# Weight slots of 2 KB, a residual reload split along the merge, a spread normalisation and a divided last tile in an eight-core decoder step

## What was changed

Weights get 18 slots of 1,024 columns, and each block is loaded in pieces of 1,024 columns, so a user waits for its piece and a slot comes free by itself. Four more gate/up blocks are loaded at the start. The residual reload is four DMAs per tile, each tied to one merged column block. After the first half's output projection the normalisation writes are given later priorities, and its scale is kept in a buffer of its own. The last tile is divided into 216 and 128 columns: on the last 128 the gain is applied per channel block before the sum of squares is complete, the last block's square goes straight to TensorE, and two wide multiplications replace eight. In attention the query of the dilation-1 group is stored in the order residue modulo 4 first, as in the dilation-4 group, so the score blocks, the numerator and the denominator sum of a range are in that order. The recurrence's mask is one 128-column block that is broadcast. Some cost estimates of the scheduler are changed.

```diff
-    wp = P.pool("w", [nc.alloc_sbuf_tensor(f"wr{i}", [128, 3072], BF16) for i in range(6)])
+    wp = P.pool("w", [nc.alloc_sbuf_tensor(f"wr{i}", [128, 1024], BF16) for i in range(18)])
...
+    class Wt:
+        def __init__(self, src, ncols, lead, after):
+            self.parts = []
+            for k in range(0, ncols, 1024):
+                n = min(1024, ncols - k)
+                b = wp.new()
+                P.dma(POOL, lambda e, b=b, k=k, n=n: e.dma_start(out=b.t[:, 0:n], in_=src[:, k:k + n]), reads=list(after),
+                      writes=[b.d], lane="w", lead=lead - 0.001 * k)
+                self.parts.append(b)
...
+    for j in range(6, 10):
+        w_first.append(wload(w_gu[0][j], 2048, after=[w_first[j - 3].p(8)]))
...
     def reload(half):
+        k = 0
         for ti in HALF[half]:
             n = TW[ti]
-            P.dma(SP, lambda e, ti=ti, n=n: e.dma_start(out=xr[:, ti * XW:ti * XW + 8 * n], in_=xd[ti, :, 0:8 * n]), reads=dxd[ti], writes=dx[ti], lane="in")
+            for q in range(4):
+                P.dma(SP, lambda e, ti=ti, n=n, q=q: e.dma_start(out=xr[:, ti * XW + 2 * q * n:ti * XW + 2 * (q + 1) * n],
+                                                                 in_=xd[ti, :, 2 * q * n:2 * (q + 1) * n]),
+                      reads=dxd[ti] + [dmT[half][0][k // 2]], writes=dx[ti][2 * q:2 * q + 2], lane="in")
+                k += 1
...
+    def to_h_later(ti, pb, gcol):
+        n = TW[ti]
+        rs = rstd(pb, n, 1024.0, [], RS(ti))
+        for c in range(8):
+            stt(lambda c=c: ht[:, c, TOFF[ti]:TOFF[ti] + n], lambda c=c: xc(ti, c), gcol[:, c:c + 1], lambda: rs.t[:, 0:n], ALU.mult, ALU.mult,
+                [dx[ti][c], rs.d, dvec], [dh[ti][c]], lead=-(3000.0 + 1500.0 * (ti * 8 + c)))
...
-                        to_h(ti, pb, gf2)
+                        (to_h_later if half == 0 else to_h)(ti, pb, gf2)
...
         si, ti = tiles[2]
+        n1 = TW[ti] - NE
...
+        for c0, n in ((0, n1), (n1, NE)):
...
+            P.flex({ACT: lambda e, v=v, g=g: e.activation(out=v(), in_=v(), func=AF.Copy, scale=g)}, reads=[dd[dp], dvec], writes=[dd[dp]])
+        end_last(ti, c0, n, dd, pb)
...
+    def end_last(ti, c0, n, dd, pb):
+        rs = rstd(pb, n, 1024.0, [])
...
+            tt(lambda q=q: yv[:, q * 4 * n:(q + 1) * 4 * n].rearrange("p (c n) -> p c n", c=4), lambda q=q: x3[:, 4 * q:4 * q + 4, c0:c0 + n],
+               lambda: rs.t[:, 0:n].unsqueeze(1).to_broadcast([128, 4, n]), ALU.mult, dd[4 * q:4 * q + 4] + [rs.d], [dq])
...
     def att_range(s, R, q4, k4, v4, q1, k1, v1, v16, P16):
...
-        tt(nsn, nsn, v16n, ALU.add, [ns.d] + P16.ds, [ns.d], engs=(DVE,))
...
+        tt(lambda: ria(ns.t), lambda: ria(ns.t), lambda: P16.t.rearrange("p (a r l) -> p r l a", a=4, r=4)[:, :, 32 * R:32 * R + 32, :],
+           ALU.add, [ns.d] + P16.ds, [ns.d], engs=(DVE,), xtra={DVE: 610.0})
...
         for r in range(16):
-            mm(lambda r=r: num.t[:, r:512:16], lambda r=r: v16.t[:, r * 128:(r + 1) * 128], lambda r=r: P16.t[:, r * 128 + 32 * R:r * 128 + 32 * R + 32],
+            mm(lambda r=r: num.t[:, (r % 4) * 128 + r // 4:(r % 4) * 128 + r // 4 + 125:4], lambda r=r: v16.t[:, r * 128:(r + 1) * 128], lambda r=r: P16.t[:, r * 128 + 32 * R:r * 128 + 32 * R + 32],
...
-                mm(lambda r=r: num.t[:, r:512:4], lambda i4=i4: v4.t[:, i4 * 128:(i4 + 1) * 128], lambda r=r: b4.t[:, r * 128:(r + 1) * 128],
+                mm(lambda r=r: num.t[:, r * 128:(r + 1) * 128], lambda i4=i4: v4.t[:, i4 * 128:(i4 + 1) * 128], lambda r=r: b4.t[:, r * 128:(r + 1) * 128],
```

More of the change, by code:

```diff
@@ L89, in __init__ @@
         self.bf = False
+        self.one = False
         self.ap = False
@@ L114, in call @@
                 self.bf = all(x.dtype == BF16 for x in aps)
+                self.one = name in ("tensor_copy", "tensor_scalar") and all(str(x.space) != "PSUM" for x in aps)
             return self
@@ L141, in op_cost @@
         else:
-            p.occ = 75 + p.n * (0.52 if p.bf else 1.04)
+            p.occ = 75 + p.n * (0.52 if p.bf or p.one else 1.04)
         p.lat = 90.0
@@ L188, in _add @@
         costs = {e: op_cost(e, f) for e, f in alts.items()}
+        for e in (xtra or {}):
+            if e in costs:
+                costs[e].occ += xtra[e]
         vbs = []
@@ L598 @@
 RAW = (0, 1, 2)
+NE = 128
 def build_nc():
     nc = bass.Bass("TRN2", target_bir_lowering=False)
-    P = Prog(nc, {"w": 10, "in": 10, "out": 16, "spill": 8, "a": 4, "bulk": 10})
+    P = Prog(nc, {"w": 18, "in": 10, "out": 16, "spill": 8, "a": 4, "bulk": 10})
     def din(name, shape):
@@ L719, in evac, with tt, stt @@
             alts[POOL] = lambda e: e.tensor_copy(out=o(), in_=i())
-        P.flex(alts, reads=rd, writes=wr)
-    def tt(o, a, b, op, rd, wr, engs=(DVE,)):
+        P.flex(alts, reads=rd, writes=wr, xtra=xtra)
+    def tt(o, a, b, op, rd, wr, engs=(DVE,), xtra=None):
         f = lambda e: e.tensor_tensor(out=o(), in0=a(), in1=b(), op=op)
-        P.flex({x: f for x in engs}, reads=rd, writes=wr)
-    def stt(o, a, s, b, op0, op1, rd, wr):
-        P.op(DVE, lambda e: e.scalar_tensor_tensor(out=o(), in0=a(), scalar=s, in1=b(), op0=op0, op1=op1), reads=rd, writes=wr)
+        P.flex({x: f for x in engs}, reads=rd, writes=wr, xtra=xtra)
+    def stt(o, a, s, b, op0, op1, rd, wr, lead=0.0):
+        P.op(DVE, lambda e: e.scalar_tensor_tensor(out=o(), in0=a(), scalar=s, in1=b(), op0=op0, op1=op1), reads=rd, writes=wr, lead=lead)
     def square(o, i, rd, wr, engs=(ACT, DVE)):
@@ L736, in square, with c, p @@
         P.flex(alts, reads=rd, writes=wr)
-    def wload(src, ncols, lead=45000.0, after=()):
[L739 to L748, removed]
+    class Wt:
[7 more added lines that the diff above has]
+                self.parts.append(b)
+        def c(self, i):
+            return self.parts[i // 8].t[:, (i % 8) * 128:(i % 8 + 1) * 128]
+        def p(self, i):
+            return self.parts[i // 8].d
+    def wload(src, ncols, lead=45000.0, after=()):
+        return Wt(src, ncols, lead, after)
     bulk = []
@@ L777, in bulk_one, with rstd @@
         outs.append(dd)
-    def rstd(pb, n, denom, rd):
-        rs = fw.new()
+    def rstd(pb, n, denom, rd, rs=None):
+        rs = rs or fw.new()
         actf(lambda: rs.t[:, 0:n], lambda: pb.t[:, 0:n], AF.Ln, [pb.d, dvc] + rd, [rs.d], scale=1.0 / denom, bias=epsc)
@@ L812, in add, with sq_to, add_to @@
             return None
+        def sq_to(self, pb, src, dsrc, start, stop):
+            n = self.n
+            q = fw.new()
+            v = lambda: q.t[:, 0:256].bitcast(BF16)[:, 0:n]
+            square(v, lambda: src, [dsrc], [q.d], self.engs)
+            mm(lambda: pb.t[:, 0:n], lambda: ones_b[:, :], v, start, stop, [q.d, dob], [pb.d])
+        def add_to(self, pb, src, dsrc, last, start, stop):
+            n = self.n
+            q = fw.new()
+            square(lambda: q.t[:, 0:n], lambda: src, [dsrc], [q.d], self.engs)
+            if self.acc is None:
+                self.acc = q
+                return
+            a = self.acc
+            if not last:
+                tt(lambda: a.t[:, 0:n], lambda: a.t[:, 0:n], lambda: q.t[:, 0:n], ALU.add, [q.d, a.d], [a.d], engs=(DVE,))
+                return
+            ob = fw.new()
+            v = lambda: ob.t[:, 0:256].bitcast(BF16)[:, 0:n]
+            tt(v, lambda: a.t[:, 0:n], lambda: q.t[:, 0:n], ALU.add, [a.d, q.d], [ob.d])
+            mm(lambda: pb.t[:, 0:n], lambda: ones_b[:, :], v, start, stop, [ob.d, dob], [pb.d])
     def hslice(ti):
@@ L888, in gate_up_one, with down_mm @@
         tt(lambda: act[:, j, off:off + n], lambda: pu.t[:, 0:n], lambda: sg.t[:, 0:n], ALU.mult, [pu.d, sg.d], [dact[si][j]])
-    def down_mm(wb, si, ti, off, dact):
-        n = TW[ti]
+    def down_mm(wb, si, ti, off, dact, n=None):
+        n = n or TW[ti]
         pd = ps.new()
         for j in range(NJ):
-            mm(lambda: pd.t[:, 0:n], lambda j=j: wb.t[:, j * 128:(j + 1) * 128], lambda j=j: act[:, j, off:off + n],
-               j == 0, j == NJ - 1, [wb.d, dact[si][j]], [pd.d])
+            mm(lambda: pd.t[:, 0:n], lambda j=j: wb.c(j), lambda j=j: act[:, j, off:off + n],
+               j == 0, j == NJ - 1, [wb.p(j), dact[si][j]], [pd.d])
         return pd
@@ L916, in finish @@
             outs.append(dd)
[L918 to L942, removed]
     class WV:
@@ L946, in __init__, with c, p @@
             self.d, self.tf = d, tf
-        @property
-        def t(self):
-            return self.tf()
+        def c(self, i):
+            return self.tf()[:, i * 128:(i + 1) * 128]
+        def p(self, i):
+            return self.d
     def late_slot(f, dp):
@@ L981, in build_nc @@
     load_x(0, 4, [])
-    w_first = [wload2(w_gu[0][0], [dx[0][1]])]
+    w_first = [wload(w_gu[0][0], 2048, after=[dx[0][1]])]
     w_first.append(wload(w_gu[0][1], 2048, after=[dx[0][5]]))
-    load_x(1, 2, [w_first[0].ds[0]])
-    w_first.append(wload(w_gu[0][2], 2048, after=[w_first[0].ds[1]]))
```

(117 more changed lines are left out.)

102 lines of the change are left out of this document (56 added, 46 removed).

## The program it belongs to

```python
def half_ffn(x, g, w_gate, w_up, w_down):
    h = rmsnorm(x, g)
    return (jax.nn.silu(h @ w_gate) * (h @ w_up)) @ w_down
# per layer (one layer, d_model 1024, d_ff 2816):
x = x + 0.5 * half_ffn(x, *ffn1)
z = rmsnorm(x, g_mix) @ w_in
#   A: dilated window attention, (window, dilation) = (128,1), (512,4), (2048,16), 4 heads x 128 each,
#      the three groups merged by their softmax denominators
#   B: HGRN2 recurrence, 4 heads, state 128 x 128, chunks of 64
#   C: 4-head cross attention into 256 memory tokens
m = sigmoid(z_gate0) * (A @ w_ba) + sigmoid(z_gate1) * (B @ w_bb) + sigmoid(z_gate2) * (C @ w_bc)
x = x + m @ w_out
x = x + 0.5 * half_ffn(x, *ffn2)
y = rmsnorm(x, g_final)
```

## Where the time went without the edit

| what | value |
|---|---|
| time, median of 3 runs | 1779.99 us (1778.88 to 1822.51) |
| profiled execution | 1777.2 us, span 1775.7 us, cores 1771.4 to 1775.7 us |
| TensorE (PE) busy | 1738.3 us, 98% of the span |
| VectorE (DVE), ScalarE (ACT) busy | 860.5 us (48%), 681.2 us (38%) |
| granted TensorE clock by core | 0.997 to 0.999 |
| DMA engines' busy share by slice | 0.2 to 0.8 |

### One profiled run, no edit

One profiled execution on the slowest core, in us unless ns is written; L12 is line 12 of the kernel. 1 busy time (PEld: TensorE's weight loads), 2 busy tenths in 40 slices (PEclk: granted clock), 3 DMA queues, 4 the chain that ended last, 5 costly groups with the idle time before them and its releaser, 6 DMA issues.

```text
span 1775.7 us, 37028 instructions; the slowest of 8 cores (1771.4 to 1775.7 us)
## 1 busy us (share of the span) xinstructions
PE 1738.3 (98%) x13809; PEld 1183.4 (67%) x13809; DVE 860.5 (48%) x1798; ACT 681.2 (38%) x1384; POOL 118.1 (7%) x225
## 2 busy tenths in 40 slices
PE   6999999999999999999999999999999999999997
PEld 4666666666677666676667666666666666666665
DVE  4667752222466655656646544764572223522225
ACT  5222331111266667676667522432242111311112
POOL 1000200000110000000000000000000000000000
PEclk9999999999999999999999999999999999999999
DMA  7845655457754552541732874585556574675732
GB/s 168 191 82 101 130 110 107 82 108 144 163 112 104 113 113 56 123 96 56 142 89 74 201 150 91 129 180 128 103 100 120 105 142 94 151 151 98 138 62 95
DMA packets 61950, 208.79 MB, mean 118 GB/s; under 512 B 7760, under 2 KB 29776, under 8 KB 59856
## 3 DMA queue, kind: packets, MB, share of 16 engines
q0 software_dynamic: 27792, 113.26, 38.6%
q1 hardware_dynamic: 33840, 93.14, 17.6%
q10 hardware_dynamic: 144, 0.03, 0.0%
HBM read 289.42 MB, written 74.22 MB: 205 GB/s over the span
## 4 chain that ended last, share of the span: by engine, by line
PE 90%; DVE 5%; issue 2%; ACT 2%; DMA 1%; DVEq 0%; ACTq 0%; SPq 0%; POOLq 0%
PE ps L704 90%; DVE xr L723 2%; DVE ht L727 1%; DMA xr<-x_in 1%; DVE fw L723 1%; ACT fw L708 0%; ACT xr L708 0%; DMA wr<-w_gu 0%; DVE fw L1331 0%; DVE xr L727 0%; ACT fw L710 0%; DVE S L1381 0%; DVE xr L717 0%; PE ps L1348 0%; ACT fw L1329 0%
## 5 line engine op out<-in xcount | busy, mean ns | idle before, releaser
L704 PE MATMUL ps<-ht,wr 128*128 128x342 bf16 (+7 forms) x6912 | 1140.7, 312 | 6.0 <-ACT ht L840 2.9
L704 PEld LDWEIGHTS ps<-ht,wr 128*128 128x128 bf16 x6912 | 659.7, 98 | 341.3 <-issue 9.7
L704 PE MATMUL ps<-ar,wr 128*128 128x342 bf16 (+2 forms) x2652 | 406.6, 308 | 0.7 <-DVE fw L723 0.7
L708 ACT ACTIVATE fw<-ps 128x342 f32<-128x342 f32 (+3 forms) x406 | 193.4, 479 | 540.7 <-PE ps L704 535.2
L704 PEld LDWEIGHTS ps<-ar,wr 128*128 128x128 bf16 x2652 | 258.8, 98 | 126.7 <-issue 1.0
L723 DVE TENSOR_TENSOR ar<-ps,fw 128x342 bf16<-128x342 f32 (+3 forms) x222 | 117.1, 532 | 328.5 <-PE ps L704 321.7
L723 DVE TENSOR_TENSOR fw<-ps,fw 128x342 f32<-128x342 f32 (+2 forms) x276 | 140.3, 513 | 154.4 <-PE ps L704 142.7
L704 PE MATMUL ps<-wr,ht 128*128 128x128 bf16 (+1 forms) x2080 | 195.9, 221 | 0.7 <-issue 0.7
L732 ACT ACTIVATE fw<-xr 128x342 f32<-128x342 f32 (+4 forms) x171 | 81.4, 487 | 272.8 <-DVE xr L727 230.7
L704 PEld LDWEIGHTS ps<-wr,ht 128*128 128x128 bf16 (+1 forms) x2080 | 154.3, 114 | 26.3 <-issue 3.7
L723 DVE TENSOR_TENSOR fw<-fw 128x342 f32<-128x342 f32 (+5 forms) x231 | 123.6, 542 | 60.4 <-ACT fw L732 53.6
(11 more groups left out here) (117 smaller groups left out, 808.8 us busy)
## 6 DMA issues: line engine op xcount, KB each, us to landing
wr<-w_gu POOLq DMA_DIRECT2D x87, 512.0 KB, 5.5
wr<-w_dn POOLq DMA_DIRECT2D x30, 704.0 KB, 6.5
wr<-w_mg POOLq DMA_DIRECT2D x16, 768.0 KB, 8.0
wr<-w_qkv POOLq DMA_DIRECT2D x12, 768.0 KB, 11.2
wr<-w_mg POOLq DMA_DIRECT2D x16, 384.0 KB, 8.2
xd_scratch<-xr SPq DMA_DIRECT2D x32, 171.0 KB, 4.5
xr<-xd_scratch SPq DMA_DIRECT2D x4, 1368.0 KB, 13.5
y_out<-xr SPq DMA_DIRECT2D x16, 342.0 KB, 4.7
```

Of the source, the lines that this page charges most:

```text
L704: P.op(PE, lambda e: e.matmul(o(), lhsT=l(), rhs=r(), start=start, stop=stop, skip_group_check=True), reads=rd, writes=wr)
L708: P.op(ACT, lambda e: e.activation(out=o(), in_=i(), func=func, scale=scale), reads=rd, writes=wr, lead=lead)
```

## Timing with the edit

Change in run time: -0.91%.

The changed kernel takes 1762.11 us (median of 4 runs, 1761.06 to 1764.44) against 1779.43 us (4 runs, 1776.9 to 1822.51). The ratio of the two is 0.9909, with a 95% interval of 0.989 to 0.9929: faster by about 16 us. (Executions of either kernel in which one die ran at a lower clock are left out of every ratio here; they are the reason for some high ends of ranges.) The profiled execution took 1764.44 us, its cores 1752.0 to 1762.7 us.

The account below looks back on a forecast made before the run. The prediction took the kernel to be bound by TensorE, busy 1738.3 us of the 1775.7 us span. Its terms summed as 1780.0 - 5 + 1 - 3 - 1.5 = 1771.5 us; it predicted 1771 us, range 1763 to 1780.

Parts of the forecast that it names:

- TensorE's 37.4 us of idle time: Whole kernel: TensorE idle 37.4 us of the 1775.7 us span, claimed as the only time the change can win from.
- the waits for VectorE's sums: Mixing stage: TensorE waits 7.2 us for attention sums; aligned layouts make one of two strided additions cheap, 3 us off.
- The end: Behind the last projection, 10.7 us: divided tile takes 5 us off, 1 us given back for 176 more matrix products.
- The gap after the first output projection: After that projection, 24 multiplications hold VectorE for 11.72 us and TensorE loses time; spreading them gives 1.5 us.
- Slots, finer loads and longer prefetch: Weight loading: these parts act on a wait that hardly exists, one of 1.5 us in the whole kernel.
- The way to the other side: Start and mixing stage: more, smaller loads and new stream order add 10 us of TensorE waiting, about 1782 us; no separate chance.

## Afterwards

### Why the prediction was right in direction and short in size

The forecast was faster by about 8.5 us, 1771 us, in a range of 1763 to 1780. The measured median, 1762.1 us, lies 0.9 us under that range (the ratio, 0.9909, applied to the 1780.0 us that the forecast started from, gives 1763.8 us); the gain was about twice the forecast (interval of the ratio 0.989 to 0.9929, 16 us).

- **The main cause** is the attention layout. With it alone put back, the changed kernel took 1771.9 us, ratio to before 0.9966 instead of 0.9909, and on the shortest core the mixing stage went from 484.1 to 497.2 us: 13.1 of the 13.5 us that this stage had gained. The forecast had 3 us for it. This is the term that was mis-sized. It has two parts, told in the next two points: 5.6 us, which the forecast did not have at all, and 7.9 us, for which it had the 3. Together they are the 13.5 us of the stage.
- **What was missing: a product can get cheaper without getting smaller.** The forecast said that the change only redistributes columns and can win only from TensorE's 37.4 us of idle time. Writing the dilation-4 numerator to every fourth PSUM column makes a 128-column product follow its predecessor by 109 ns, to adjacent columns by 56 ns. With only that stride restored in the changed kernel, the mixing stage took 5.6 us more (489.7 against 484.1) with no wait for VectorE added, and the total was 1769.4 us. A busy engine is not an engine at its peak: the stride was inside the busy time.
- **What was sized too small: the waits for VectorE's sums.** The forecast saw TensorE wait 7.2 us for them and gave 3 us, because one of two slow additions per range stays and the final multiplication gets slower. In the kernel before, with only the second addition aligned, the waits for the sums fell to 1.1 us and the mixing stage by 7.9 us (total 1769.8 us). Halving the number of slow additions took away nearly all of the wait, since a wait was 0.5 us on average and 0.9 us at most, and one addition shortened by 0.62 us. The slower multiplication is read by the merge, much later; one product waited for it, 0.5 us, so it should not have been set against the gain. The Trainium skill, in "VectorE: DVE Perf Modes", section "What auto-detection actually checks", says that the faster 16-bit mode of a two-source operation wants every tensor at step 1 or -1; the trace agrees in kind, with 0.42 us for the aligned additions and 1.04 to 1.05 us for the strided ones.
- **The order matters as well.** With the scheduler's cost estimates of before, TensorE waited 4.9 us for the sums in 14 waits instead of 0.8 us in 2, and the mixing stage took 489.3 us on the shortest core, 5.2 more. The forecast left the estimates out. In the total this is not separable (1763.8 us, ratio 0.9932, interval 0.9909 to 0.9955), but the shortest cores of ten executions, 1754.9 to 1757.2 us, all lie above those of the changed kernel, 1751.3 to 1754.5. The 5.2 us are not a third part beside 5.6 and 7.9: they are what the layout's gain loses without the new estimates. In the new layout the sum that stands last, right before the product, is the one that is still strided; that this is why the estimates matter here is argued, not tested.
- **The end was sized right.** Forecast: 5 us off behind the last projection and 1 us back for the shorter products. On the shortest cores, 10.9 us lie behind the last projection with the tile put back whole and 6.4 us with it divided, 4.5 us off; the stretch from the first output projection to that point takes 614.5 us whole and 615.1 us divided, about 0.5 us back.
- **The gap after the first output projection was sized right.** Forecast 1.5 us; with the last tile whole, the part from that projection to the last product took 617.2 us against 618.7, and TensorE's two waits of 0.68 and 0.67 us in it are gone. That the spread normalisation did it was not tried by itself.
- **Slots, finer loads and longer prefetch** were forecast at nothing, since TensorE waited 1.5 us for one weight load in the whole kernel. With the old slots and loads put back, the kernel took 1763.9 us (ratio 0.9922, interval 0.9906 to 0.9937); the stretch up to the mixing stage was 1.3 us longer. Nearly right. The way to the other side, 10 us of added waiting at the start and in the mixing stage from smaller loads and a new order, did not come: the start kept its time (498.3 us before, 497.8 after, to the mixing stage) and the waits in the mixing stage fell.
- **What was given back.** Shortest core against shortest core the gain is 19.4 us (1771.4 to 1752.0), but the time is that of the slowest core, and in the profiled executions the cores spread over 10.7 us after the change and 4.3 before (6.3 to 8.6 in the three others of the kernel after). Stops of TensorE and stretches of lower clock, which the last section shows, make up most of that spread; the forecast had no term for them.

### What to carry to other kernels

When an engine is 98% busy, look at the spacing of its operations of one shape before taking its busy time as fixed: two spacings for the same shape can be, as here, a stride that a layout can undo. A half-idle engine can hold the path if its operation stands right before the next one of the engine that sets the time. So judge each shortened operation by who waits for it, not by its engine's load; here it could be paid for with a longer one that hardly anybody waits for. Where a scheduler works on cost estimates, check them together with the layout: with the old estimates, 5.2 us of the gain in the mixing stage went.

### What the runs showed of the hardware

- A TensorE product of 128 columns that writes every fourth fp32 PSUM column follows the one before by 109 ns, one that writes adjacent columns by 56 ns (granted clock 1.0, the 2.4 GHz level). Products of 32 columns were at 29 ns whether they wrote every sixteenth PSUM column (before) or every fourth (after), and in the kernel after products of 128 columns that wrote four runs of 32 adjacent columns were at 56 ns too.
- On six of the eight cores of the changed kernel, TensorE stopped at about 561 us, for 1.3 to 3.9 us from start to start, between two 32-column products of one group; nothing that the profile shows releases it. Core 1, timeline of TensorE, then three windows (length, busy us of PE, PEld, DVE, ACT, POOL, granted clock, DMA share, GB/s):

```profile
565.35 1.19 PE L713 MATMUL ps<-xr 128*128 128x32 bf16 x12 [3.71 <-issue]
```

```profile
561.50:565.00 3.50, 0.14 (x5) 0.02 (x1) 2.25 (x5) 2.33 (x4) 0.00 (x0) 1.00 0.02 7
566.00:570.00 4.00, 4.00 (x30) 2.68 (x28) 0.94 (x2) 0.51 (x1) 0.00 (x0) 0.70 0.01 4
...
735.00:743.00 8.00, 7.68 (x59) 4.82 (x56) 4.17 (x11) 2.87 (x6) 1.59 (x3) 0.57 1.08 163
```

- The stop sits at the same place with the old attention layout (seven of eight cores, 1.7 to 3.9 us). With the old weight slots three cores stop near 566 us, by 1.6 to 2.1 us, and four between 962 and 968 us, by 1.3 to 1.9 us. The kernel before has one stop of that length on its eight cores, 1.35 us on core 2 at 767 us.
- The stops go with the loading of the program. The page of the kernel after, and core 1's DMA in the window 562 to 564 us, have

```profile
q8 instruction: 117, 1.92, 0.4%
```

```profile
q8 instruction: 1, 0.02, 2.9%
```

that is, 117 blocks of 16 KB on queue q8, one per 239 of TensorE's recorded instructions, on average 15 us apart. The kept traces have 56 stops without a releaser of 0.9 us or more (behind the first 10 us); every one of them ends 2.2 to 3.1 us after the start of such a block. Of 38 equally long waits that have a releaser, 4 do. On the six cores that stop near 561 us the block starts at 559.7 to 562.9 us, on the two that do not at 558.3 and 558.5 us. By these times TensorE had run out of instructions and waited for the next block. This is inferred from when things happen: no run changed the loading, and why a block starts later on one core than on another stays open.
- After the stop the clock can fall. On core 1 the mean granted clock is 0.70 in the window 566 to 570 us: for part of it TensorE ran at the 1.2 GHz level. The Trainium skill, in "TensorE: Matmul & The Clock Gate", section "HAM oscillation — how this bites in real kernels", describes such a fall of the clock behind a pause of the engine. The trace agrees on cores 1, 2 and 5, where the clock from 565 to 569 us is 0.58, 0.57 and 0.50; on cores 0, 3 and 7, with stops of 1.6, 1.3 and 2.7 us, it is 1.00 there. And core 1 runs at 0.57 from 735 to 743 us with no stop before it: in the 5 us ahead of that window TensorE is busy all the time at a clock of 1.00.
- Core 1 spent 493.9 us in the mixing stage, core 6, which shows no such stop, 484.1. Of this difference, by the starts of the same VectorE instructions on both cores, about 5 us arise at the stop near 561 us and the lower clock behind it, about 1.5 us around a second stop at 606 us, and 3 us where the clock is low from 735 us on.
